# Layer B's chunk inverse: 16x16 diagonal blocks solved on VectorE in place of three doubling levels on TensorE, and the first convolution tap on ScalarE

## The chip, the cores and the metric

The program runs on one core of a Trainium2 chip. Its time is the device time of one execution in microseconds. The kernel before was run three times: 2187.85, 2191.17 and 2193.52 us, so its median is 2191.17 us. The core has five engines that run side by side, each through its own list of instructions in order: TensorE (PE, its weight loads shown apart as PEld), VectorE (DVE), ScalarE (ACT), GpSimd (POOL) and SyncE (SP), which issues the large DMAs. They wait for each other through semaphores only.

## The reference, cut to what matters

The program is one inference step of a two-layer trunk. Layer A is a windowed attention, layer B a gated delta rule; the change touches layer B alone, for the prompt of 1024 tokens. Layer B has 8 heads of width 128. Its chunked delta rule is

```python
proj = h @ w_in                                   # q, k, v, gates
conv = xpad[:, 0:T] * conv_w[0]                   # 4 taps along the tokens
for wi in range(1, CONV_W):
    conv = conv + xpad[:, wi:wi + T] * conv_w[wi]
q, k, v = split(silu(conv));  q = l2norm(q) * SCALE;  k = l2norm(k)
lmat = where(strict, einsum('nbhik,nbhjk->nbhij', kb, kc) * decay, 0.0)
sol = triangular_solve(lmat, rhs, left_side=True, lower=True, unit_diagonal=True)
u, w = sol[..., :dv], sol[..., dv:]
aqk = einsum('nbhik,nbhjk->nbhij', qc, kc) * decay
# scan over the chunks
v_new = u_i - w_i @ S
o_i   = qg_i @ S + aqk_i @ v_new
S     = S * exp(gl_i) + kdec_i.T @ v_new
```

The kernel works with chunks of 128 tokens, so each head has 8 chunks, and the triangular solve is done with the explicit inverse of a 128x128 unit lower triangular matrix per chunk.

## The kernel before, in words

Layer B is a loop over 16 groups, `G` from 0 to 15. A group is one half of one head: 4 chunks of 128 tokens, handled side by side. After the 16 groups comes a 17th pass that only finishes the last group. Each pass has 16 slots, `s` from 0 to 15. In each slot every engine does, in this order of its own code, a step of the inverse of group `G` (`matrix_step`), a step of the scan over chunks of the group before (`chunk_step` for `G-1`), and pieces of later work. TensorE also has units of the projection `h @ w_in` in each slot: one unit (`unit`) is one 128x128 by 128x352 product, which the trace shows as two instructions of L2089. The list `slots` says how many units stand ahead of the chunk step in a slot and how many behind it. In groups 0 to 12 there are 36 units a group, in group 13 there are 20, in group 14 there are 16.

The scan takes four rounds of three steps, "a", "b" and "c" (`RSLOT`), one round per chunk, in slots 0 to 2, 4 to 6, 8 to 10 and 12 to 14. Step a multiplies keys and queries with the state (`ks`, `qs`); VectorE turns `ks` into a right side `r_sb`. Step b multiplies the inverse with it (`tr`); ScalarE copies that to `vn`. Step c makes the output and the state's update (`av`, `su`); VectorE adds both (L2569, L2576).

The inverse is built by doubling. `LT` is the strict matrix with its decay, masked for the whole group. Slot 0 spreads the decay exponents over a tile (`rl`, `ra`), ScalarE takes the exponentials (`exps`, L2349), slot 2 has the products `kk` and `qk`, which VectorE multiplies in (L2513). Then VectorE makes a first approximation of the inverse of the 32x32 diagonal blocks, which is right within 2x2 blocks, in `MTd` (L2518, L2522); slot 3 transposes it on TensorE (`m`) and ScalarE copies it to `Md` (L2411). Slots 4 to 15 hold six levels `k` = 1 to 6 of two products each: `x{k}` at the even slot, `zz{k}` (or `zt6`) at the odd one. Level `k` joins blocks of size 2 to the power of k to blocks twice as large. Levels 1 to 4 work within the 32x32 diagonal blocks: `x` is 16 small products, `zz` is 32 (`to_blocks`, L2163; a product is two instructions in the trace). Level 5 is 16 and 16 small products, level 6 is `to_tiles` (L2155). VectorE reads each result out of its bank: L2532 and L2542 for levels 1 to 4, L2537 and L2549 for level 5, L2539 and L2553 for level 6. After level 4, GpSimd spreads the 32x32 blocks into the wide tiles `M_half` and `MT` (`spread_diagonals`, L2719), and VectorE waits for that (semaphore `spread`) before it reads out `zz5`.

Later groups' inputs are made meanwhile. VectorE convolves q, k and v of group `G+2` (`conv`, i = 0, 1, 2, each with 4 taps: L2444 for the first, L2446 for the other three), at the slots of `conv_at`. ScalarE applies silu to each (`silu`, L2325) at the slots of `silu_at`, and GpSimd then squares q and k (`squares`, L2705), each behind its own silu. GpSimd's own order in a pass is: convolution of sample tokens, output scaling, `squares(G + 2)`, `spread_diagonals(G)`.

## Time and profile before

| | |
|---|---|
| median of three runs | 2191.17 us (2187.85 to 2193.52) |
| span of the profiled execution | 2184.1 us |
| PE busy | 2144.2 us, 98% of the span |
| DVE busy | 937.9 us, 43% |
| ACT busy | 663.6 us, 30% |
| POOL busy | 456.1 us, 21% |
| L2163, the small products, on PE | 7680 instructions, 1121.1 to 1705.7 us |

The profiled execution has no time of its own on the page; its span, from the first to the last instruction, is 7.1 us below the median of the runs, and what lies around the span is the launch. A matmul's busy time overlaps that of the next, so the cost of a run of matmuls is read from the start of the run to the start of the next run, not from its busy time. In the timeline, a row is a run of like instructions, with the time of its first start, its length, its count, and in brackets the idle time of the engine ahead of it.

### The profile page before, as it was taken

The page shows a single profiled execution, that of the slowest core. Times are in us where ns is not written, and L with a number is a line of the kernel's source. Part 1 is how long each engine was busy: PE and PEld are TensorE (multiplying, and loading weights), DVE is VectorE, ACT ScalarE, POOL GpSimd, SP SyncE. Part 2 cuts the span into 40 slices and gives each one's busy share as a digit, 9 for nine tenths or more (in the row PEclk, how much of TensorE's full clock was granted, in tenths as well). Part 3 has the DMA queues.
Part 4 walks back from the last instruction along what each step waited for, and adds up shares of the span by engine and source line. Part 5 has one row for each costly group of instructions (what it writes and reads, how often), then busy time and mean ns, then how long its engine had stood idle before and what let it go on. Part 6 is the DMA issues. An engine that isn't in the chain of part 4 may idle for free.

```text
span 2184.1 us, 46735 instructions
## 1 busy us (share of the span) xinstructions
PE 2144.2 (98%) x19630; PEld 1530.3 (70%) x19630; DVE 937.9 (43%) x2431; ACT 663.6 (30%) x1589; POOL 456.1 (21%) x642
## 2 busy tenths in 40 slices
PE   8999999999999999999999999999999999999998
PEld 6888888888888876554667666676666666665444
DVE  5244453354344344322355555655556233333252
ACT  4122321312222131311234443444344344542101
POOL 0512241242123205000132322322321210020000
PEclk9999999999999999999999999999999999999999
DMA  7412211212221166666012212222110172114451
GB/s 233 153 39 71 76 38 34 78 45 66 59 59 42 32 210 231 216 208 213 22 66 84 68 73 84 68 75 81 60 52 14 45 275 91 39 64 146 133 169 53
DMA packets 210278, 210.99 MB, mean 97 GB/s; under 512 B 14262, under 2 KB 181654, under 8 KB 209151
## 3 DMA queue, kind: packets, MB, share of 16 engines
q1 hardware_dynamic: 198070, 148.27, 22.6%
q0 software_dynamic: 12000, 59.73, 7.1%
q8 instruction: 158, 2.59, 0.5%
q14 instruction: 50, 0.40, 0.1%
HBM read 179.56 MB, written 68.23 MB: 113 GB/s over the span
## 4 chain that ended last, share of the span: by engine, by line
PE 50%; DVE 0%; ACT 0%; issue 0%; DVEq 0%
PE bank L2089 19%; PE bank L2803 8%; PE bank L3293 7%; PE bank L2147 4%; PE bank L2163 4%; PE bank L2145 2%; PE bank L2155 1%; PE bank L2819 1%; PE bank L2828 1%; PE bank L3271 1%; PE bank L3304 0%; PE bank L2178 0%; PE bank L3200 0%; PE bank L3177 0%; PE bank L2811 0%
## 5 line engine op out<-in xcount | busy, mean ns | idle before, releaser
L885 PE MATMUL bank<-arena 128*128 128x256 f32 (+1 forms) x2688 | 631.7, 386 | 0.0
L885 PEld LDWEIGHTS bank<-arena 128*128 128x128 f32 x2688 | 494.5, 190 | 75.3
L2089 PE MATMUL bank<-arena 128*128 128x352 f32 x1296 | 469.2, 474 | 1.1 <-issue 1.0
L2089 PEld LDWEIGHTS bank<-arena 128*128 128x128 f32 x1296 | 213.9, 190 | 59.5 <-issue 1.8
L2803 PE MATMUL bank<-arena 128*128 128x352 f32 x576 | 176.4, 459 | 0.0
L3293 PE MATMUL bank<-arena 128*128 128x512 f32 x360 | 167.5, 599 | 0.0
L2147 PEld LDWEIGHTS bank<-arena 128*128 128x128 f32 x864 | 125.1, 191 | 38.7 <-issue 2.4
L2803 PEld LDWEIGHTS bank<-arena 128*128 128x128 f32 x576 | 106.6, 190 | 53.3
L2163 PEld LDWEIGHTS bank<-arena 32*32 32x32 f32 x7680 | 78.9, 105 | 90.5 <-issue 39.2
L1339 POOL TENSOR_TENSOR arena<-arena 128x272 f32<-128x272 f32 (+1 forms) x48 | 31.4, 655 | 508.1 <-ACT arena L1059 488.1
L2147 PE MATMUL bank<-arena 128*128 128x128 f32 x864 | 131.1, 277 | 2.0 <-issue 1.8
L1321 POOL TENSOR_TENSOR arena<-arena 128x512 f32<-128x512 f32 x96 | 122.7, 1278 | 10.7 <-POOL arena L1321 0.9
L1658 PE MATMUL bank<-arena 128*128 128x512 f32 x248 | 118.7, 602 | 1.7 <-DMA arena<-in_w_out_a 1.6
L2446 DVE SCALAR_TENSOR_TENSOR arena<-arena 128x512 f32<-128x512 f32 x144 | 116.0, 806 | 1.2
L3293 PEld LDWEIGHTS bank<-arena 128*128 128x128 f32 x360 | 64.4, 189 | 70.4 <-issue 70.4
L2163 PE MATMUL bank<-arena 32*32 32x16 f32 (+1 forms) x7680 | 97.0, 183 | 3.9 <-issue 2.9
L922 PE MATMUL bank<-arena 128*128 128x128 f32 x396 | 79.3, 276 | 8.4 <-ACT arena L1094 7.2
L1167 DVE COPY arena<-bank 128x256 f32<-128x256 f32 (+1 forms) x208 | 78.7, 383 | 14.0 <-PE bank L922 14.0
L1094 ACT ACTIVATE arena<-arena 128x256 f32<-128x256 f32 (+1 forms) x128 | 59.7, 466 | 82.3 <-DVE arena L1183 74.5
L922 PEld LDWEIGHTS bank<-arena 128*128 128x128 f32 x396 | 53.2, 141 | 29.8 <-ACT arena L1094 8.4
L2711 POOL TENSOR_TENSOR arena<-arena 128x512 f32<-128x512 f32 x16 | 21.0, 1313 | 245.6 <-DVE arena L2486 245.6
L2368 ACT ACTIVATE arena<-arena 128x128 f32<-128x128 f32 x64 | 25.7, 402 | 150.7 <-DVE arena L2569 114.4
(426 smaller groups left out, 2709.3 us busy)
## 6 DMA issues: line engine op xcount, KB each, us to landing
arena<-in_w_in_a SPq DMA_DIRECT2D x48, 512.0 KB, 5.2
arena<-in_w_in_b SPq DMA_DIRECT2D x40, 512.0 KB, 3.9
arena<-in_cache_win_k SPq DMA_DIRECT2D x48, 256.0 KB, 5.3
arena<-in_cache_win_v SPq DMA_DIRECT2D x48, 256.0 KB, 4.2
out<-arena SPq DMA_DIRECT2D x40, 256.0 KB, 3.3
arena<-in_w_mem_kv SPq DMA_DIRECT2D x16, 512.0 KB, 8.2
arena<-in_cache_mem_k SPq DMA_DIRECT2D x32, 256.0 KB, 4.2
arena<-in_cache_mem_v SPq DMA_DIRECT2D x32, 256.0 KB, 4.1
```

The source lines that it names most:

```text
L885: m = nc.tensor.matmul(o[:, 0:hi - lo], w, y, start=k == 0 and i in (0, 1, 3, 5), stop=k == KH - 1, skip_group_check=i in (2, 4, 6))
L922: m = nc.tensor.transpose(tB[e % 2][:, c * P:(c + 1) * P], src, ident)
L1094: nc.scalar.activation(pr[:, x % 2, c:256], sS[:, x % 2, c:256], ACT.Exp, bias=nm, accum_out=l).then_inc(p_done, 1)
L1167: nc.vector.tensor_copy(dst, tB[e % 2][:, lo:lo + w]).then_inc(t_read, 1)
L1321: nc.gpsimd.tensor_tensor(*v).then_inc(w_sums, 1)
L1658: i = nc.tensor.matmul(bank[BY0 + half][:, :], brT[:, k, n * P:(n + 1) * P], wo_a(k)[:, half * 512:(half + 1) * 512], start=j == 0, stop=j ...
L2089: m = nc.tensor.matmul(bank[j % 3][:, 0:PART], ring.slots[:, (B1 + b) % RING, k, :], part_in(k, part_), start=k == 0, stop=k == KD - 1)
L2147: m = nc.tensor.matmul(o[:, c * P:(c + 1) * P], l, r, start=True, stop=True)
L2163: m = nc.tensor.matmul(o[quarter(i), lo:lo + r.free_size()], l, r, start=True, stop=True)
L2446: x = nc.vector.scalar_tensor_tensor(out=dst, in0=src, scalar=cw, in1=dst, op0=ALU.mult, op1=ALU.add)
L2803: m = nc.tensor.matmul(bank[part_][:, 0:PART], ring.slots[:, (B2 + b) % RING, k, :], part_in(k, part_), start=k == 0, stop=k == KD - 1)
L3293: m = nc.tensor.matmul(bank[BY0 + half][:, :], brT[:, k, n * P:(n + 1) * P], wo_b(k)[:, half * 512:(half + 1) * 512], start=j == 0, stop=j ...
```

## The change

The levels 1 to 3 of the inverse go away from TensorE, and so does the transpose `m`. Slot 1 now has the products `kk` and `qk`, slot 2 the transposes of k and v (before it was the other way round). Behind `kk`, VectorE picks the 16x16 diagonal blocks out of `LT` (`picked`). In slots 3 to 8 it solves them: `base_rows` sets `Md` to the identity and transposes a broadcast of `picked` into 2048 columns (`spread_rows`), `base_step` runs 15 times, each a multiply and a subtract that wait for one another, and `base_turned` transposes `Md` into `MTd`. TensorE goes on with level 4 at slot 10. The 36 units of a group are dealt out anew over the slots. The first tap of the convolution of groups 2 and later is done by ScalarE (`first_tap`), the taps 1 to 3 stay on VectorE in slots 1 to 3, 9 to 11 and 13 to 15, and the three silus stand at slots 7, 12 and 15 in each group. GpSimd's order in a pass is as before.

```diff
-    slots = [[(1, 2)] * 4 + [(1, 1)] * 12] * (NG_ - 3) + [[(1, 2)] * 4 + [(0, 1)] * 8 + [(0, 0)] * 4]
+    full = [(1, 2), (1, 1), (1, 1)] + [(1, 2)] * 6 + [(1, 1)] + [(1, 1), (0, 1)] * 3
+    slots = [full] * (NG_ - 3) + [[(1, 2)] * 4 + [(0, 1)] * 8 + [(0, 0)] * 4]
-    PREP = {0: ("rl", "ra"), 1: ("kt", "vt"), 2: ("kk", "qk"), 3: ("m",)}
+    PREP = {0: ("rl", "ra"), 1: ("kk", "qk"), 2: ("kt", "vt")}
+    LEVEL_AT = 2 + 2 * FIRST_LEVEL
+    BASE_STEPS = {3: 1, 4: 3, 5: 3, 6: 3, 7: 2, 8: 3} if FIRST_LEVEL == 4 else {3: 1, 4: 2, 5: 2, 6: 2}
-    conv_at = [{1 + w + 4 * i + 3 * (i == 2): (i, w) for i in range(3) for w in range(CW)},
-               {w + 4 * i: (i, w) for i in range(3) for w in range(CW)}]
-    silu_at = [{7: 0, 9: 1, 15: 2}, {7: 0, 8: 1, 12: 2}]
+    TAP_AT = {0: 0, 8: 1, 12: 2}
+    conv_at = {s + w: (i, w) for s, i in TAP_AT.items() for w in range(1, CW)}
+    silu_at = {7: 0, 12: 1, 15: 2}
...
+        def first_tap(g, i):
+            h, gr = g // 2, g % 2
+            act.wait_ge(pr_, NPB * h + (2 * i + 2 if gr == 0 else 7 + i))
+            nc.scalar.activation(qkvT[:, h % 2, i, gr * 512:(gr + 1) * 512], xpad[:, i, gr * 512:gr * 512 + 512],
+                                 ACT.Copy, scale=cwT[:, 0, i * HB + h:i * HB + h + 1]).then_inc(tap, 1)
...
+                            nc.vector.tensor_tensor(picked[q].rearrange("p c j b -> p c b j"),
+                                                    LT[q, :, q].rearrange("p c (b j) -> p c b j", j=BASE),
+                                                    mats[q, M_HSEL, 4:4 + NBASE].unsqueeze(1).unsqueeze(3)
+                                                    .to_broadcast([32, 4, NBASE, BASE]), ALU.mult).then_inc(base, 1)
...
+        def base_rows(G):
+            dve.wait_ge(base, NBS * G + 4)
+            nc.vector.tensor_copy(Md, mats[:, M_HSEL, 64:96].unsqueeze(1).to_broadcast([P, 4, 32]))
+            nc.vector.transpose(spread_rows.rearrange("p (a b e) -> p a b e", b=NBASE, e=BASE),
+                                picked.rearrange("p c j b -> p (c j) b").unsqueeze(3)
+                                .to_broadcast([P, 4 * BASE, NBASE, BASE])).then_inc(base, 1)
+        def base_step(G, n):
+            j = BASE - 1 - n
+            done = NBS * G + 5 + 2 * n
+            rows_ = spread_rows.rearrange("p (c j b e) -> p c j b e", c=4, j=BASE, b=NBASE)[:, :, j, :, 0:j]
+            m = Md.rearrange("p c (b e) -> p c b e", e=BASE)
+            t = below.rearrange("p (c b) x -> p c b x", c=4)[:, :, :, 0:j]
+            dve.wait_ge(base, done)
+            nc.vector.tensor_tensor(t, rows_, m[:, :, :, j:j + 1].to_broadcast([P, 4, NBASE, j]), ALU.mult).then_inc(base, 1)
+            dve.wait_ge(base, done + 1)
+            nc.vector.tensor_tensor(m[:, :, :, 0:j], m[:, :, :, 0:j], t, ALU.subtract).then_inc(base, 1)
+        def base_turned(G):
+            dve.wait_ge(base, NBS * (G + 1))
+            nc.vector.transpose(flat(MTd), flat(Md)).then_inc(mt0, 1)
```

ScalarE, a group with even `G`, from the first silu (slot 7) to the third (slot 15), before. L2325 is silu, L2360 the copy of `qs`, L2363 the copy of `tr`, L2368 the square of an output, L2310, L2314 and L2315 copies of finished projection pieces.

```order
L2325 ACTIVATE arena<-arena 128x512
L2360 ACTIVATE arena<-bank,arena 128x128
L2363 COPY arena<-bank 128x128
L2310 COPY arena<-bank 128x352
L2325 ACTIVATE arena<-arena 128x512
L2368 ACTIVATE arena<-arena 128x128
L2360 ACTIVATE arena<-bank,arena 128x128
L2363 COPY arena<-bank 128x128
L2314 COPY arena<-bank 128x320
L2315 COPY arena<-bank 128x8x4
L2368 ACTIVATE arena<-arena 128x128
L2325 ACTIVATE arena<-arena 128x512
```

The same stretch of ScalarE in the changed kernel. L2332 is silu, L2338 the first tap, L2374 the copy of `qs`, L2377 of `tr`, L2382 the square, L2317, L2321 and L2322 the pieces.

```order
L2332 ACTIVATE arena<-arena 128x512
L2374 ACTIVATE arena<-bank,arena 128x128
L2317 COPY arena<-bank 128x352
L2338 ACTIVATE arena<-arena 128x512
L2377 COPY arena<-bank 128x128
L2382 ACTIVATE arena<-arena 128x128
L2374 ACTIVATE arena<-bank,arena 128x128
L2321 COPY arena<-bank 128x320
L2322 COPY arena<-bank 128x8x4
L2332 ACTIVATE arena<-arena 128x512
L2338 ACTIVATE arena<-arena 128x512
L2377 COPY arena<-bank 128x128
```

The second silu (k) moved from ahead of the fourth round's copy of `qs` (slot 12) to behind it, and two taps joined the list.

VectorE, from behind the second read-out of `kk` and `qk`, in slots 3 to 5, before. L2446 is a convolution tap of the three, L2444 the first tap, L2532 and L2542 the read-outs of `x1` and `zz1`, L2563 the right side `r_sb`, L2485 and L2486 and L2462 small factors.

```order
L2446 SCALAR_TENSOR_TENSOR arena<-arena 128x512 x2
L2532 TENSOR_TENSOR arena<-bank,arena 128x32x2
L2563 SCALAR_TENSOR_TENSOR arena<-bank,arena 128x128
L2444 TENSOR_SCALAR arena<-arena 128x512
L2542 TENSOR_TENSOR arena<-arena,bank 128x2x32x2
L2485 RECIPROCAL arena<-arena 128x4
L2486 TENSOR_TENSOR arena<-arena 128x4
L2462 RECIPROCAL arena<-arena 128x2x4
```

VectorE in the changed kernel from slot 3 on. L2574 and L2575 are `base_rows`, L2587 and L2589 a base step, L2461 a convolution tap, L2603 the right side.

```order
L2574 COPY arena<-arena 128x128
L2575 STREAM_TRANSPOSE arena<-arena 128x2048
L2587 TENSOR_TENSOR arena<-arena 128x8x15
L2589 TENSOR_TENSOR arena<-arena 128x8x15
L2461 SCALAR_TENSOR_TENSOR arena<-arena 128x512
L2603 SCALAR_TENSOR_TENSOR arena<-bank,arena 128x128
L2587 TENSOR_TENSOR arena<-arena 128x8x14
L2589 TENSOR_TENSOR arena<-arena 128x8x14
L2587 TENSOR_TENSOR arena<-arena 128x8x13
L2589 TENSOR_TENSOR arena<-arena 128x8x13
```

The read-outs of levels 1 to 3 and the first taps are gone from VectorE, and the wide transpose and the first base steps stand ahead of and behind the right side `r_sb` of the second round.

## Rows read from the trace of the kernel before

**Rows 1.** Page, part 1: each engine's busy time and share of the span.
```profile
PE 2144.2 (98%) x19630; PEld 1530.3 (70%) x19630; DVE 937.9 (43%) x2431; ACT 663.6 (30%) x1589; POOL 456.1 (21%) x642
```
**Rows 2.** Busy time by stretch: one full group, group 13, groups 1 to 12.
```profile
core 0: us, PE busy (x) PEld busy (x) DVE busy (x) ACT busy (x) POOL busy (x), PEclk, DMA share, GB/s
1381.39:1420.24 38.85, 38.85 (x722) 26.95 (x721) 23.61 (x62) 17.34 (x46) 17.46 (x40) 1.00 0.25 78
1617.54:1651.28 33.74, 32.10 (x697) 22.77 (x696) 23.64 (x62) 16.79 (x45) 15.65 (x35) 1.00 0.25 67
1142.77:1617.54 474.77, 469.03 (x8658) 325.46 (x8657) 267.89 (x710) 197.31 (x501) 132.91 (x268) 1.00 0.20 71
```
**Rows 3.** Timeline of PE within one group: a unit, norm sums, slots 4 and 5.
```profile
1350.32 0.76 PE L2089 MATMUL bank<-arena 128*128 128x352 f32 x2
1350.91 0.38 PE L2147 MATMUL bank<-arena 128*128 128x128 f32 x2
...
1356.80 0.71 PE L2178 MATMUL bank<-arena 128*32 128x1 f32 x64
...
1359.41 0.44 PE L2163 MATMUL bank<-arena 32*32 32x16 f32 x32
1359.78 0.86 PE L2089 MATMUL bank<-arena 128*128 128x352 f32 x2
1360.48 0.61 PE L2147 MATMUL bank<-arena 128*128 128x128 f32 x4
1360.92 0.76 PE L2089 MATMUL bank<-arena 128*128 128x352 f32 x2
1361.61 0.73 PE L2163 MATMUL bank<-arena 32*32 32x16 f32 x64
1362.27 0.86 PE L2089 MATMUL bank<-arena 128*128 128x352 f32 x2
```
**Rows 4.** Timeline of DVE, same group: dependent small operations, a tap, level 5.
```profile
1368.40 0.17 DVE L2475 TENSOR_TENSOR arena<-arena 128x4 f32<-128x4 f32 x1
1368.60 0.17 DVE L2476 SCALAR_TENSOR_TENSOR arena<-arena 128x4 f32<-128x4 f32 x1
1379.93 0.88 DVE L2549 TENSOR_SCALAR arena<-bank 32x128 f32<-32x128 f32 x3 [0.49 <-PE bank L2163]
```
**Rows 5.** Groups of instructions by shape, 1101 to 1715 us.
```profile
L2513 DVE TENSOR_TENSOR arena<-arena,bank 128x512 f32<-128x512 f32 x32 | 21.9, 684 | 24.4 <-PE bank L2147 24.4
L2444 DVE TENSOR_SCALAR arena<-arena 128x512 f32<-128x512 f32 x44 | 21.5, 488 | 0.0
L2518 DVE TENSOR_TENSOR arena<-arena 32x128 f32<-32x128 f32 x64 | 18.4, 288 | 1.2
L2532 DVE TENSOR_TENSOR arena<-bank,arena 128x64 f32<-128x64 f32 x64 | 14.2, 223 | 54.9 <-PE bank L2163 54.9
```
**Rows 6.** Timeline of ACT, same group: a copy of `qs`, a piece, a silu.
```profile
1361.12 0.37 ACT L2360 ACTIVATE arena<-bank,arena 128x128 f32<-128x128 f32 x1 [1.76 <-PE bank L2147]
...
1373.06 0.45 ACT L2310 COPY arena<-bank 128x352 f32<-128x352 f32 x1 [0.33 <-PE bank L2089]
1373.41 0.63 ACT L2325 ACTIVATE arena<-arena 128x512 f32<-128x512 f32 x1
```
**Rows 7.** Timeline of POOL, same group: squares of k, then the spread.
```profile
1374.12 1.04 POOL L2705 TENSOR_TENSOR arena<-arena 128x512 f32<-128x512 f32 x1 [3.30 <-ACT arena L2325]
1376.31 1.64 POOL L2719 TENSOR_TENSOR arena<-arena 128x256 f32<-128x256 f32 x2 [1.14 <-DVE arena L2542]
```
**Rows 8.** Timeline of PE in layer A: two gaps.
```profile
792.66 0.49 PE L961 MATMUL bank<-arena 128*128 128x128 f32 x2 [1.51 <-DVE arena L1167]
794.70 0.48 PE L922 MATMUL bank<-arena 128*128 128x128 f32 x1 [1.56 <-ACT arena L1094]
```
**Rows 9.** Busy time and granted clock there, columns as in rows 2.
```profile
793.00:794.00 1.00, 0.14 (x2) 0.00 (x0) 0.29 (x1) 1.00 (x1) 0.94 (x2) 0.74 1.12 290
795.00:800.00 5.00, 4.62 (x13) 3.63 (x13) 1.95 (x6) 0.60 (x2) 0.00 (x0) 0.50 0.34 79
```

More of the change, by code:

```diff
@@ L40 @@
 LEVELS = 7
+FIRST_LEVEL = 4
+BASE = 1 << FIRST_LEVEL
 HALF = TOK // 2
@@ L1895, in build @@
     MTd, Md = (sb[:, small_at + o:small_at + o + P].rearrange("p (c e) -> p c e", e=32) for o in (0, P + 16))
[L1896 to L1901 removed]
+    X = {k: upper[:, P * (k - 1):P * k].rearrange("p (c e) -> p c e", e=32) for k in range(FIRST_LEVEL, LEVELS - 1)}
+    NBASE = 32 // BASE
+    picked = upper[:, 0:P].rearrange("p (c j b) -> p c j b", j=BASE, b=NBASE)
+    below = upper[:, P:2 * P].rearrange("p (a x) -> p a x", x=BASE)
+    qsq, ksq = (upper[:, 640 + 512 * i:1152 + 512 * i].rearrange("p (c e) -> p c e", e=P) for i in range(2))
+    M_half = upper[:, 1664:1920].rearrange("p (c e) -> p c e", e=P // 2)
+    X_last = upper[:, 1920:2176].rearrange("p (c e) -> p c e", e=P // 2)
+    spread_rows = upper[:, 2176:2176 + 4 * BASE * 32]
     junk_s, junk_p = take(P), take(1)
@@ L1950, in p_names @@
     def p_names(s):
-        if s < 4:
-            return PREP[s]
+        if s < LEVEL_AT:
+            return PREP.get(s, ())
         k, x = level_of(s)
@@ L1963, in r_names @@
         return {"a": (f"ks{c}", f"qs{c}") if c else (), "b": (f"tr{c}",), "c": (f"av{c}", f"su{c}")}[x]
-    reader_of = lambda n: "act" if n in ("m", "ss") or n[:2] in ("qs", "tr") else "dve"
+    reader_of = lambda n: "act" if n == "ss" or n[:2] in ("qs", "tr") else "dve"
     work = [(0, "ss")]
@@ L1985, in build @@
     (pd, pr_, wk, rd_act, rd_dve, cvd, sild, sqd, hdv, hda, exd, mt0, onm, sqo, fac, tails, sqrt_o, cstep, xzero,
-     cvs, spread) = (
+     cvs, spread, base, tap) = (
         sem(f"b_{n}") for n in (
@@ L2212, in matrix_step @@
                 pe.wait_ge(sild, 3 * (G + 1))
+                to(G, "kk", [(ch(k_, c), ch(k_, c)) for c in cs])
+                to(G, "qk", [(ch(k_, c), ch(q, c)) for c in cs])
+            elif s == 2:
                 to(G, "kt", [(ch(k_, c), None) for c in cs])
                 to(G, "vt", [(ch(v, c), None) for c in cs])
-            elif s == 2:
-                to(G, "kk", [(ch(k_, c), ch(k_, c)) for c in cs])
-                to(G, "qk", [(ch(k_, c), ch(q, c)) for c in cs])
-            elif s == 3:
-                pe.wait_ge(mt0, G + 1)
-                to_blocks(G, "m", [(i, 32 * n, MTd[quarter(i), n, :], ident[quarter(i), quarter(i)])
-                                   for n in range(4) for i in range(4)])
-            else:
+            elif s >= LEVEL_AT:
                 k, x = level_of(s)
@@ L2225, in matrix_step @@
                 if x == "x":
-                    readout(pe, G, "m" if k == 1 else f"zz{k - 1}")
+                    if k == FIRST_LEVEL:
+                        pe.wait_ge(mt0, G + 1)
+                    else:
+                        readout(pe, G, f"zz{k - 1}")
                     if k < LEVELS - 2:
@@ L2408, in _ @@
                         exps(G, "ra", AT, GR[G % 2][0])
-                    elif s == 3:
-                        b = left(act, G, "m")
-                        nc.scalar.copy(flat(Md), b[:, 0:P]).then_inc(rd_act, 1)
                 if s == AT_ROOTS:
@@ L2424, in _ @@
                     norm_logs(G + 1)
-                if G + 2 < NG_ and s in silu_at[G % 2]:
-                    silu(G + 2, silu_at[G % 2][s])
+                if G + 2 < NG_ and s in silu_at:
+                    silu(G + 2, silu_at[s])
+                if G + 2 < NG_ and s in TAP_AT:
+                    first_tap(G + 2, TAP_AT[s])
     @block.vector
@@ L2435, in conv @@
             h, gr = g // 2, g % 2
-            if w:
+            if w == 1 and g > 1:
+                dve.wait_ge(tap, 3 * (g - 2) + i + 1)
+            elif w:
                 after(dve, cstep, stepped[0])
@@ L2661, in _ @@
                     factors(G + 1)
-                if G + 2 < NG_ and s in conv_at[G % 2]:
-                    conv(G + 2, *conv_at[G % 2][s])
+                if G < NG_ and s in BASE_STEPS:
+                    before = sum(n for t, n in BASE_STEPS.items() if t < s)
+                    if not before:
+                        base_rows(G)
+                    for n in range(before, before + BASE_STEPS[s]):
+                        base_step(G, n)
+                    if s == BASE_END:
+                        base_turned(G)
+                if G + 2 < NG_ and s in conv_at:
+                    conv(G + 2, *conv_at[s])
         out_factors(NG_ - 1)
@@ L2728, in _ @@
         pool.wait_ge(gev, 2)
-        for k in range(1, LEVELS - 2):
+        for k in range(FIRST_LEVEL, LEVELS - 2):
             nc.gpsimd.memset(X[k], 0.0).then_inc(xzero, 1)
```

36 lines of the change are left out of this document (13 added, 23 removed).

## The prediction

> **What bounds the kernel now.** I read the page's busy shares first: TensorE is busy for 98% of the span [rows 1]. Then busy time by stretch. Groups 1 to 12 of layer B take 474.8 us, 39.6 us each, and TensorE has only 5.7 us without work in them; within one of them, from 1381.39 us, there is no gap at all, while VectorE is busy for 23.6 of 38.85 us [rows 2]. So in these groups each microsecond that TensorE is spared is gained, as long as nothing else becomes late. Last I read the timelines of one group on four engines, to see what each result waits for.
>
> **What goes from TensorE.** From start to start, the run of 32 instructions of an `x` (1359.41 to 1359.78) takes 0.37 us, and I take the same for `m`, which has as many; the run of 64 (a `zz`, 1361.61 to 1362.27) takes 0.66 us. Around them stand projection units. The two instructions of a unit take 0.70 us behind a small run (1359.78 to 1360.48) and 0.59 us between large ones (1350.32 to 1350.91), so I put 0.10 us of changeover on each side of an `x` or `zz`, 0.2 a run, and none for `m`, which has another small run behind it [rows 3]. Removed per group: 4 x 0.37 + 3 x 0.66 + 6 x 0.2 = 4.66 us. If nothing else were late, 16 groups would save 75 us.
>
> **What comes to VectorE.** The transpose, the copy and the base steps have no counterpart in the trace, but their form has. A dependent tiny operation starts 0.20 us behind the one before and lasts 0.17 [rows 4]; 64 columns take 0.223, 128 take 0.288, 512 take 0.684 us [rows 5], so a length of N columns costs 0.16 us + 1.04 ns x N, and waiting for the one before 0.03 us. The 30 operations of the base steps have 8j columns with j from 15 to 1, twice, together 1920 columns: 30 x 0.19 + 1920 x 0.00104 = 7.7 us. The wide transpose of 2048 columns: at the same slope 0.16 + 2.13 = 2.3 us; the bounds are 1.2 us (two columns a step, as the first tap's 512 columns in 0.488 us nearly do) and 4.5 us (half the rate); I take 2.3, since every row of VectorE with fp32 read from two places has this slope. The copy and the last transpose are 0.5 us, the four picks 4 x 0.288, as the four operations of L2518 they replace. Away go 3 x 0.223 + 3 x 0.288, one L2522 of 0.29 and three first taps, 1.5 us. Net +7.0 us: VectorE comes to about 30.6 us of a group of 34 to 38. ScalarE gains three taps, each at most the 0.63 us of a silu of that size, and loses a small copy; it is busy for 17.3 of 38.85 us [rows 2, 6], and that is hidden.
>
> The Trainium skill (Vector Engine (DVE) Microarchitecture Reference, 3.8 The reshape front-end) says that the transpose keeps one element per cycle and lane, the value I took; no row of this trace shows a transpose. The same page (5.2 Measured stream behaviour) says that a destination which hops every element streams at 1.71 to 2.5 ns a column and not 1.05. The picks write with a step of two words, so by it the four would last an estimated 0.35 to 0.75 us longer a group; L2518 wrote densely, and no row bears on it.
>
> Is VectorE late with that? I lay one group out in time from the start of `rl` on TensorE. A product of 128x128 takes 0.22 us there (`ks` and `qs` 0.45, 1360.48 to 1360.92), a transpose I put at half, a unit at 0.59, the norm sums L2178 at 0.64 [rows 3]. Up to the end of the second round's `ks` and `qs` (slot 4) stand: `rl` and `ra` 0.87, `kk` and `qk` 1.78, `kt` and `vt` 0.87, three pairs of scan products 1.35, a `tr` 0.22, the norm sums 0.64, 11 units 6.5 with 0.2 of changeover: 12.4 us. Three more units, and `tr` of slot 5 wants the right side `r_sb` at 14.2. VectorE begins `kk` at about 4.2; then follow, start to start, `kk` 0.7, picks 1.1, `qk` 0.6, tap 0.7, `kt` and `vt` 1.2, the two results of `av` and `su` 0.45, tap 0.7, copy and wide transpose 2.4, first step 0.6, tap 0.7: it is at 13.4, and `r_sb` stands at 13.7. Slack 0.5 us. Next round: TensorE has 12 units, `tr`, `av`, `su`, `ks`, `qs` to 20.6, two more units, four transposes and a unit to its `tr` at 22.9; VectorE has base steps of 1.8, 1.6, 1.5 and 0.9 us, small factors of 1.9 in all, two results 0.45, and ends `r_sb` at 22.0. The last steps and the turn, 1.5 us, end at 23.5; TensorE wants `MTd` for level 4 at 23.7. So the steps just fit, with slacks of 0.2 to 0.9 us; for what doesn't, I allow 0.2 us a group.
>
> **What is late next.** `zz5` may only be read out behind GpSimd's spread; GpSimd does that behind its squares of k, and these wait for the silu of k. That silu moves from slots 8 and 9 to slot 12, behind the copy of the fourth `qs`. Times from the start of that `ks` on TensorE: ScalarE's copy of `qs` begins 0.64 us on (1360.48 to 1361.12) and lasts 0.37. Each second group, a piece's copy follows when its unit has ended, 1.26 us on (0.45 and a busy time of 0.76, then latency), and takes 0.35 until the silu begins; so the silu begins at 1.0 or 1.6 [rows 3, 6]. Then silu 0.63, latency 0.08, squares 1.04, 0.08, spread 1.64, 0.05, read-out of `zz5` 0.88, 0.05 [rows 4, 6, 7]: 4.45 us. `x6` can begin at 5.45 or 6.05 us. TensorE has 2.5 us of work for that time (`ks` and `qs` 0.45, a unit 0.69, `zz5` 0.38, `tr` 0.32, a unit 0.69). It waits 2.95 or 3.55 us in each of groups 0 to 13, mean 3.2. In the kernel before, the spread ended at 1377.95 and the read-out began at 1379.93, so that path had 2 us to spare [rows 4, 7]. In TensorE's queue behind `x6` stand the last scan step, the units of slots 14 and 15 and the next group; nothing passes it.
>
> **The sum.** Groups 1 to 12: 12 x (4.66 - 3.2 - 0.2) = 15 us gained. Group 0 has no scan between its steps, so VectorE's base steps take TensorE's wait as well: 4.66 - 1.7 - 1.8, about 1 gained. Group 13 has 20 units (33.7 us before [rows 2]); VectorE with convolution and base steps is the longer, TensorE waits in rounds 2 and 3 and again for the spread; laid out by slots it takes 2.5 us more than before. Groups 14 and 15, without units enough to cover 10 us of base work, 1 us more together. Net -12.5 us against the profiled span of 2184.1, and the same off the median 2191.2 of the runs (the span lies 7.1 below it): 2178.7. To that I add 2.3 us for one fall of the clock, next.
>
> **Rivals.** 1. *TensorE's clock falls in the new wait.* In layer A two gaps of 1.51 and 1.56 us stand 2 us apart, and the granted clock goes from 1.00 to 0.50 at their end, where it still is from 795 to 800 us: 1.2 GHz over 4.62 us of busy time, 2.3 us lost [rows 8, 9]. The new wait has as much idle time in one piece; the 5.7 us of shorter gaps in groups 1 to 12 left the clock at 1.00 [rows 2]. If all 14 waits did so: +32 us, 2211. The row has one case after two gaps with work between, mine is one gap: I put one wait in fourteen into the forecast and 0.13 on most of them. The Trainium skill (TensorE: Matmul & The Clock Gate, Part 1) says that the throttled state is the default and activity releases it; by that rule the fall is likelier than my one in fourteen, and the time would be that of this rival. 2. *The VectorE chain is longer* (wide transpose at 4.5 us, or strided picks and short rows at less than full rate). It decides from 0.5 us on: beyond that the right side `r_sb` of the second round is late in each group. With 2.2 us more: 12 x 1.7 + 3 x 2.2 = 27 us, so 2191.2 - 12.5 + 27 = 2206, slower. For it speaks that nothing shows the transpose; against it, that all fp32 rows have one slope. 3. *The spread isn't late*, or by much less, since GpSimd would get to it sooner than I think: 12 x (4.66 - 0.2) = 54 us gained, 2137; halfway, 2160. For it: the whole wait is read from orders, no row shows it; against: each link has a row. 4. *Work goes but nothing is gained* (many small waits of 1.3 us a group, between cases): 2190.
>
> **Chances.** Forecast, 2172 to 2185: 0.42. Rival 1: 0.13. Rival 2: 0.18. Rival 3: 0.14. Rival 4: 0.13. Three runs of this kernel lie 0.26% apart, so 0.3% (6.6 us, from 2184.6 to 2197.8) is what a measurement can tell from no change. Faster: nearly all of the forecast, and rival 3: 0.53. Same: rival 4 and the edges: 0.2. Slower: rivals 1 and 2 but for their edges: 0.27. The range that leaves a fifth out goes from 2150 to 2208; the forecast's own range is 2172 to 2185.
>
> **What would show it.** The profile after should have 2560 instructions in place of the 7680 of L2163, PE idle of 2.9 to 3.5 us just ahead of the successor of L2155 (`x6`), released by VectorE's read-out of `zz5`, and VectorE's idle ahead of that read-out released by GpSimd's second spread operation. The wide transpose should last 2.3 us, a base operation 0.17 to 0.29. A group should take 37.8 us. I am wrong if PE's idle sits at `tr` of slots 5 or 9 (VectorE late), if a group has PEclk below 1, or if `x6` waits less than 2 us.

## The result: slower, against the forecast

The changed kernel takes 2220.39 us (median of 4 runs, 2209.91 to 2224.32), the kernel before 2189.68 us (4 runs, 2187.85 to 2193.52). The ratio is 1.0126, with a 95% interval of 1.0099 to 1.0153: 1.3% slower. I had forecast 2181 us and a range from 2150 to 2208, so size and sign are both wrong. The profiled execution took 2219.07 us, with a span of 2217.0. Only 2.1 us lie around the span there, so most of the 7.1 us by which the profiled span of the kernel before lay under its median was a difference between executions, and not the launch.

The page's busy shares, which answer to [rows 1]:

```profile
PE 2106.1 (95%) x14510; PEld 1505.6 (68%) x14510; DVE 1045.5 (47%) x2805; ACT 681.8 (31%) x1615; POOL 448.6 (20%) x639
```

TensorE has 5120 instructions fewer, as the change says. It is busy for 38 us less and yet the span is 33 us longer: what was taken from it came back as idle time, and some of the rest ran more slowly. Busy time by stretch shows both. The two stretches are groups 2 to 12 and group 13, each from the `x6` of one group to the `x6` of the next; they answer to [rows 2].

```profile
core 0: us, PE busy (x) PEld busy (x) DVE busy (x) ACT busy (x) POOL busy (x), PEclk, DMA share, GB/s
1185.01:1635.67 450.66, 399.53 (x4425) 279.78 (x4425) 319.70 (x909) 195.67 (x484) 112.46 (x233) 0.95 0.19 67
1635.67:1677.61 41.94, 33.37 (x374) 23.04 (x374) 29.19 (x83) 17.11 (x43) 13.60 (x32) 0.83 0.20 53
```

In the first stretch, 11 groups, TensorE is idle for 51 us where it had 5.7 us in twelve groups before (4.41 of the 51 are one stretch for which the trace shows no cause, at 1341 us). A group lasts 41.0 us on average, against 39.6. The granted clock is 0.95 where it was 1.00.

Two waits stand in every full group. The timeline of PE around one group, only pieces with idle time ahead of them (in brackets, with what ended it):

```profile
1395.18 1.07 PE L2163 MATMUL bank<-arena 64*32 64x64 f32 x16 [3.43 <-DVE arena L2562]
1425.76 0.44 PE L2171 MATMUL bank<-arena 32*32 32x16 f32 x32 [1.17 <-DVE arena L2594]
1435.87 0.64 PE L2163 MATMUL bank<-arena 64*32 64x64 f32 x16 [2.80 <-DVE arena L2562]
```

L2163 is `x6`, behind VectorE's read-out of `zz5`. L2171 is the first product of level 4, behind the turn of the base blocks (L2594). The chain of waits ahead of the first `x6` of these lines names each link:

```profile
1390.39 0.43 ACT arena L2321
1390.82 0.09 ACT arena L2322
1390.91 0.53 ACT arena L2332
1391.44 0.07 issue
1391.51 1.04 POOL arena L2753
1392.55 1.60 POOL arena L2767 x2
1394.20 0.05 issue
1394.25 0.28 DVE arena L2562
```

So: the copies of a finished piece (L2321, L2322), silu of k (L2332), GpSimd's squares (L2753), GpSimd's spread (L2767), VectorE's read-out. No first tap (L2338) stands in the chain. The work on `zz5` itself had ended before TensorE's wait of 3.43 us began. The piece at 1395.18 also tells of the clock: the same 16 instructions take 1.07 us there and 0.64 at 1435.87. Busy time and clock around that wait, columns as above, answer to [rows 9]:

```profile
1392.00:1393.00 1.00, 0.00 (x0) 0.00 (x0) 0.00 (x0) 0.20 (x2) 1.00 (x2) 1.00 0.94 269
1393.00:1394.00 1.00, 0.00 (x0) 0.00 (x0) 0.00 (x0) 0.00 (x0) 1.00 (x2) 0.69 0.56 168
1395.18:1400.00 4.82, 4.82 (x31) 3.18 (x33) 2.33 (x5) 0.49 (x2) 2.63 (x8) 0.50 0.03 8
1400.00:1401.00 1.00, 1.00 (x16) 0.80 (x13) 0.41 (x2) 0.00 (x0) 0.00 (x0) 0.90 0.16 45
```

Here the clock goes to 1.2 GHz (0.50) within the wait itself and stays there for some 5 us of work behind it. Most of the falls are shorter and come later: at the wait that ends at 1226.03 us the clock is 1.00 in the wait and 0.51 over the 3.47 us of work behind it, and behind the one that ends at 1266.00 us there is 1.0 us of work at 1.00 before it falls.

```profile
1222.60:1226.03 3.43, 0.00 (x1) 0.01 (x1) 0.91 (x4) 0.45 (x2) 3.34 (x7) 1.00 0.51 150
1226.03:1229.50 3.47, 3.47 (x23) 2.80 (x24) 1.41 (x4) 0.19 (x1) 2.63 (x8) 0.51 0.04 12
```

A fall comes at 12 of the 14 waits for `x6`; the two without (they end at 1435.87 and 1596.25 us) are both of 2.80 us. In slices of 20 us from 1180 to 1600 us, 9 of 21 show a clock of 0.93 or less. The lowest of them, 0.66, holds two falls, and one of these goes with the idle stretch of 4.41 us. Two intervals that both end with a wait of 3.43 us differ by 1.6 us with and without a fall at their start (41.0 and 39.4 us).

VectorE's new operations, by shape, 1140 to 1580 us (instructions, then busy us and mean ns):

```profile
L2575 DVE STREAM_TRANSPOSE arena<-arena 128x2048 f32<-128x2048 f32 x11 | 25.3, 2301 | 0.0
L2526 DVE TENSOR_TENSOR arena<-arena 32x128 f32<-32x128 f32 x44 | 12.5, 284 | 1.4
L2589 DVE TENSOR_TENSOR arena<-arena 128x88 f32<-128x88 f32 x11 | 10.0, 906 | 0.4
L2587 DVE TENSOR_TENSOR arena<-arena 128x16 f32<-128x16 f32 x10 | 5.6, 557 | 0.3
L2587 DVE TENSOR_TENSOR arena<-arena 128x88 f32<-128x88 f32 x11 | 2.2, 203 | 0.0
```

The wide transpose takes the 2.3 us I had put, the picks (L2526) 0.284 us. But one base step of 88 columns takes 906 ns where the other of the same width takes 203, and steps of 16 and 24 columns average 0.55 us (one of the two is slow in each group, in turn). The timeline shows what stands beside them:

```profile
1416.61 1.03 POOL L2759 TENSOR_TENSOR arena<-arena 128x512 f32<-128x512 f32 x1 [3.48 <-DVE arena L2501]
1416.78 0.97 DVE L2589 TENSOR_TENSOR arena<-arena 128x88 f32<-128x88 f32 x1
...
1423.64 1.04 POOL L2753 TENSOR_TENSOR arena<-arena 128x512 f32<-128x512 f32 x1 [2.19 <-ACT arena L2332]
1423.78 0.94 DVE L2587 TENSOR_TENSOR arena<-arena 128x16 f32<-128x16 f32 x1
```

Each slow step ends with a GpSimd operation that began just before it. L2759 scales the outputs, L2753 squares q. The trace of the kernel before already had this, and I had not looked for it: a convolution tap of 128x512, 0.74 us by itself, takes 1.21 to 1.44 us where it meets GpSimd's squares, in 15 cases, and ends each time 0.55 us behind them. A read-out from a bank beside the same kind of operation (L2569) is not held. In the kernel before:

```profile
1369.78 1.04 POOL L2705 TENSOR_TENSOR arena<-arena 128x512 f32<-128x512 f32 x1 [5.45 <-PE bank L2147]
1369.94 1.43 DVE L2446 SCALAR_TENSOR_TENSOR arena<-arena 128x512 f32<-128x512 f32 x1
...
1374.12 1.04 POOL L2705 TENSOR_TENSOR arena<-arena 128x512 f32<-128x512 f32 x1 [3.30 <-ACT arena L2325]
1374.44 0.29 DVE L2569 TENSOR_TENSOR arena<-bank,arena 128x128 f32<-128x128 f32 x1 [0.75 <-PE bank L2147]
```

That made two suspects beside the spread: the clock, and these held steps.

### The profile page after: what moved, and what is told of

Its sections match the earlier page's. It is cut to its first block, busy times and chain, and to the rows that moved or that the text cites. A ratio compares the mean times of both kernels' runs of the same rounds, so it can differ in the third digit from the quotient of the medians.

```text
span 2217.0 us, 36777 instructions
## 1 busy us (share of the span) xinstructions
PE 2106.1 (95%) x14510; PEld 1505.6 (68%) x14510; DVE 1045.5 (47%) x2805; ACT 681.8 (31%) x1615; POOL 448.6 (20%) x639
## 4 chain that ended last, share of the span: by engine, by line
PE 34%; DVE 13%; ACT 2%; POOL 2%; issue 1%; DVEq 0%
PE bank L2097 9%; PE bank L2851 8%; PE bank L3341 7%; DVE arena L2589 2%; PE bank L2155 2%; DVE arena L2587 2%; DVE arena L2575 2%; DVE arena L2461 1%; PE bank L2171 1%; PE bank L2163 1%; POOL arena L2767 1%; DVE arena L2521 1%; DVE arena L2535 1%; ACT L2351 1%; PE bank L2153 1%
## 5 line engine op out<-in xcount | busy, mean ns | idle before, releaser
L887 PEld LDWEIGHTS bank<-arena 128*128 128x128 f32 x2688 | 494.5, 190 | 75.3
L2097 PE MATMUL bank<-arena 128*128 128x352 f32 x1296 | 462.3, 480 | 0.1
L2097 PEld LDWEIGHTS bank<-arena 128*128 128x128 f32 x1296 | 226.5, 196 | 74.0 <-issue 1.8
L2851 PE MATMUL bank<-arena 128*128 128x352 f32 x576 | 176.4, 459 | 0.0
L2155 PEld LDWEIGHTS bank<-arena 128*128 128x128 f32 x864 | 130.8, 201 | 57.6 <-DVE arena L2603 13.6
L2155 PE MATMUL bank<-arena 128*128 128x128 f32 x864 | 139.6, 289 | 13.9 <-DVE arena L2603 8.2
L2851 PEld LDWEIGHTS bank<-arena 128*128 128x128 f32 x576 | 106.6, 190 | 53.3
L1323 POOL TENSOR_TENSOR arena<-arena 128x512 f32<-128x512 f32 x96 | 122.7, 1278 | 10.8 <-POOL arena L1323 0.9
L3341 PEld LDWEIGHTS bank<-arena 128*128 128x128 f32 x360 | 64.4, 189 | 70.4 <-issue 70.4
L2461 DVE SCALAR_TENSOR_TENSOR arena<-arena 128x512 f32<-128x512 f32 x144 | 108.6, 754 | 0.7
L2382 ACT ACTIVATE arena<-arena 128x128 f32<-128x128 f32 x64 | 25.7, 402 | 211.9 <-DVE arena L2609 191.5
L924 PE MATMUL bank<-arena 128*128 128x128 f32 x396 | 79.3, 276 | 8.4 <-ACT arena L1096 7.2
L2753 POOL TENSOR_TENSOR arena<-arena 128x512 f32<-128x512 f32 x32 | 33.5, 1048 | 202.6 <-ACT arena L2332 169.4
L924 PEld LDWEIGHTS bank<-arena 128*128 128x128 f32 x396 | 53.2, 141 | 29.8 <-ACT arena L1096 8.4
L1058 ACT COPY arena<-bank 128x272 f32<-128x272 f32 (+1 forms) x48 | 18.3, 380 | 166.7 <-PE bank L887 166.7
L2589 DVE TENSOR_TENSOR arena<-arena 128x120 f32<-128x120 f32 (+14 forms) x240 | 64.9, 271 | 8.2
```

The source lines that it names most:

```text
L887: m = nc.tensor.matmul(o[:, 0:hi - lo], w, y, start=k == 0 and i in (0, 1, 3, 5), stop=k == KH - 1, skip_group_check=i in (2, 4, 6))
L924: m = nc.tensor.transpose(tB[e % 2][:, c * P:(c + 1) * P], src, ident)
L1323: nc.gpsimd.tensor_tensor(*v).then_inc(w_sums, 1)
L2097: m = nc.tensor.matmul(bank[j % 3][:, 0:PART], ring.slots[:, (B1 + b) % RING, k, :], part_in(k, part_), start=k == 0, stop=k == KD - 1)
L2155: m = nc.tensor.matmul(o[:, c * P:(c + 1) * P], l, r, start=True, stop=True)
L2461: x = nc.vector.scalar_tensor_tensor(out=dst, in0=src, scalar=cw, in1=dst, op0=ALU.mult, op1=ALU.add)
```

## The experiments

The theory after the traces: the wait at `x6` costs about 44 us (14 waits, mean 3.1), the clock that falls in it 20 to 26, the wait at level 4 about 13. Rival theories: the base steps on VectorE are simply too much; or the first tap on ScalarE pushes silu of k out and so makes the wait (the chain above speaks against it, since no tap is in it). Eight kernels were run, in two sets and on two chips: e1 to e4, where the kernel before took 2190.89 us, and e5 to e8, where it took 2188.6. e1 was not run again in the second set, so a difference of a few us between it and e5 to e8 is best taken from the ratios to the kernel before, with their intervals.

**e1_spread_first**: on GpSimd, the spread of this group ahead of the squares of the group after next.

```diff
+            spread_diagonals(G)
             squares(G + 2)
-            spread_diagonals(G)
```

> The changed kernel with one edit: in GpSimd's list of a pass, the spread of the 32x32 blocks stands ahead of the squares of group G+2. Theory (the spread is late because it stands behind the squares, which wait for the silu of k in slot 12; TensorE's idle time before x6, 3.43 or 2.80 us in turn, then also lets the clock fall): the spread follows the read-out of zz4 in slot 11, the idle time before x6 goes (0 to 0.3 us), PEclk stays at 1.00 in the full groups, and the wait before level 4 (1.15 us) stays. 12 full groups and group 13 gain 3.1 + 1.3 us each: 2219 - 57 = about 2162 us, which is below the kernel before (2190). Rival (VectorE as a whole is too full, and the wait before x6 is only where its lateness shows): the wait moves to other places, and the time stays above 2200. A second reading in the same trace: if a base step of VectorE is held up by a GpSimd operation on SBUF that runs beside it, the slow step at 24 and 16 columns (508 and 462 ns) goes to 0.19 us, since the squares no longer stand there, and the one at 88 columns (885 ns) stays.

Measured: 2140.58 us (2138.67 to 2149.11), ratio to before 0.9783 [0.9759, 0.9806]. It is 2.2% faster than the kernel before, and 80 us faster than the changed kernel. Ten groups of its trace, from level 4 to level 4:

```profile
1203.48:1556.58 353.10, 346.73 (x4020) 243.63 (x4020) 284.63 (x826) 177.41 (x440) 115.53 (x224) 1.00 0.22 79
```

A group takes 35.3 us at full clock, and TensorE is idle for 0.6 us of it. The wait at `x6` is gone, the one at level 4 is down from 1.15 to 0.40 us. I had expected 2162. Some 10 us of the 21 more are the squares of q, which no longer run beside the last base steps (the 16 columns take 176 ns), so that the wait at level 4 fell, where I had left it at 1.15 us; the other half is not broken down. This is also what rival 3 of the prediction priced, the spread not late, at 2137 us.

**e2_silu_11**: silu of k one slot earlier, nothing else.

```diff
-            silu_at = {7: 0, 12: 1, 15: 2}
+            silu_at = {7: 0, 11: 1, 15: 2}
```

> The changed kernel with one edit: the second silu (k) stands in slot 11 in place of 12, ahead of the fourth copy of qs. Theory: it can begin when the tap of slot 11 ends, some 2 us earlier than now, so the spread ends 2 us earlier, TensorE waits 0.6 to 1.2 us before x6 instead of 2.8 to 3.43, and the clock does not fall: 13 groups gain about 2.1 + 1.3 us, 2219 - 45 = about 2175 us. Rival (the squares and the silu have nothing to do with it): no change, 2219.

Measured: 2167.0 us (2165.57 to 2173.92), 0.9894 [0.9877, 0.991]. The rows of `x6` and level 4 on PE, 1140 to 1580 us (the last columns are idle time before them, and what ended it):

```profile
L2163 PE MATMUL bank<-arena 64*32 64x64 f32 x384 | 15.7, 222 | 12.0 <-DVE arena L2562 12.0
L2171 PE MATMUL bank<-arena 32*32 32x16 f32 x1120 | 13.6, 180 | 12.3 <-DVE arena L2594 12.3
```

The wait at `x6` is 1.03 us a group in place of 3.1, 14 x 2.1 = 30 us less. The time falls by 53. The rest goes with the clock, which is 1.00 in nearly all full groups: waits of 1.0 and 1.2 us leave it alone. Its one fall between 1180 and 1600 us goes with an idle stretch of 4.44 us, ahead of a small product, that has no cause in the trace. The wait at level 4 is as it was.

**e3_before_silu_12**: the kernel before, with silu of k in slot 12 in every group, and nothing else of the change but one thing that came with it: in groups with odd `G`, silu of v moves from slot 12 to slot 15, as it does in the change.

```diff
-    silu_at = [{7: 0, 9: 1, 15: 2}, {7: 0, 8: 1, 12: 2}]
+    silu_at = [{7: 0, 12: 1, 15: 2}, {7: 0, 12: 1, 15: 2}]
```

> The kernel before with one edit: the second silu (k) stands in slot 12 in every group, in place of slot 9 or 8; nothing else of the change is in it. Theory: the same chain (fourth qs copy, silu, squares, spread, read-out of zz5) ends 5.5 to 6.0 us behind the start of the fourth ks; TensorE has 3.1 us of work in that time here, so it waits 2.4 to 2.9 us before x6 in 14 groups, and the clock falls in some: 2190 + 14 x (2.65 + 0 to 1.6) = 2227 to 2250 us. Rival (what costs is VectorE's added work, the base steps): 2190, unchanged.

Measured: 2228.35 us (2224.02 to 2230.45), 1.0173 [1.0155, 1.0191]. The slots of the silus alone make the old kernel 37 us slower:

```profile
L2155 PE MATMUL bank<-arena 64*32 64x64 f32 x352 | 15.3, 231 | 21.5 <-DVE arena L2549 21.5
```

L2155 is `x6` there. It waits 2.09 or 2.21 us in twelve groups and 3.98 us in group 13, together 30 of the 37 us. In groups with even `G` silu of v stayed where it was, and the wait is as long there to within 0.12 us, so it is silu of k that makes it. The clock falls behind some of these waits: the slices of 20 us from 1140 to 1620 us show 0.91 in 5 of 24, four of them at a wait for `x6` and one, at 1341 us, behind an idle stretch of 1.58 us that has no cause in the trace.

**e4_fillers**: the changed kernel, and on TensorE, just ahead of its wait for `x6`, four products of 128x128 by 128x352 whose result nobody reads.

```diff
+    o = bank_free(G, f"x{k}")
+    for _ in range(FILLERS):
+        nc.tensor.matmul(o[:, 0:PART], ident, part_in(0, 0), start=True, stop=True)
     readout(pe, G, f"zz{k - 1}")
```

> The changed kernel with one addition: ahead of the wait for zz5, in groups 0 to 13, TensorE does 4 products of 128x128 by 128x352 (8 instructions, 2.36 us) into the bank that x6 overwrites afterwards; the result is the same. They fit into the idle time of 2.8 to 3.43 us and delay nothing. Theory (the fall of the clock behind the wait costs 1.6 us in most groups): PEclk stays at 1.00, the matmuls behind x6 run at full rate, and 2219 falls by 15 to 25 us, to 2194 to 2204. Rival (the low clock only covers time that is lost anyway): 2219, unchanged, or a little longer.

Measured: 2193.05 us (2190.71 to 2201.46), 1.0016 [1.0005, 1.0027]. TensorE gets work that is of no use, `x6` still begins when the spread lets it (behind the four products it waits another 0.43 or 1.06 us for the read-out of `zz5`), and the kernel is 27 us faster than without; I had expected 15 to 25. A slice of 20 us that holds one wait of each kernel, first the changed one:

```profile
1300.00:1320.00 20.00, 16.57 (x168) 12.13 (x169) 10.19 (x24) 8.24 (x22) 8.01 (x18) 0.91 0.21 61
```

```profile
1300.00:1320.00 20.00, 18.93 (x183) 13.74 (x182) 15.57 (x33) 9.19 (x24) 10.31 (x25) 1.00 0.18 50
```

The clock is at 1.00 in all slices from 1180 to 1600 us. So this prices the falls, at 27 us by the medians and 24 by the two ratios, whose intervals don't meet. It may be a few us too much: the two profiled executions are 23 us apart, and about 3 of these are an idle stretch without a shown cause, of 4.41 us in one and of 1.41 in the other. The changed kernel's own row agrees: a clock of 0.95 over 450.66 us is an estimated 23 us, a part of it while TensorE idled. The rest of the way to e1 is 52 us; the idle times that e1 takes away are 44 (`x6`) and 14 x 0.75 = 10 (level 4).

**e5_scale_late**: e1, and GpSimd's scaling of the outputs behind the spread; for that, the turning of the outputs is read in slot 15.

```diff
-    AT_SS, AT_ROOTS, AT_INV, AT_LOGS, AT_FACTORS, AT_OT = 3, 4, 5, 6, 7, 9
+    AT_SS, AT_ROOTS, AT_INV, AT_LOGS, AT_FACTORS, AT_OT = 3, 4, 5, 6, 7, 15
-            if G > 1:
-                scale_outputs(G - 2)
             spread_diagonals(G)
+            if G > 1:
+                scale_outputs(G - 2)
             squares(G + 2)
```

> This kernel is the changed one with spread_diagonals of this group ahead of the squares of the group after next on GpSimd (2140.6 us so far, full group about 35.0 us), and beside that GpSimd's scaling of the outputs stands behind the spread, and the turning of the outputs on TensorE is read in slot 15 and not 9. In the trace of that kernel the 128x88 base steps on VectorE take 885 ns on average where their neighbours of like width take about 210, and GpSimd's scaling runs beside them. Theory: a GpSimd operation on SBUF holds up a VectorE step of the base. Then 128x88 falls to about 0.21 us, the wait of TensorE before level 4 falls from 0.40 to 0 to 0.1 us, and the time to about 2134 us (13 x 0.4 to 0.7 less). Rival: the width 88 itself, or what follows it, is slow: 128x88 stays at 0.88 and the time at 2140.

Measured: 2138.98 us (2136.88 to 2146.21), 0.9765 [0.9741, 0.9789]. The step of 88 columns, first in e1, then here (1100 to 1750 us):

```profile
L2589 DVE TENSOR_TENSOR arena<-arena 128x88 f32<-128x88 f32 x16 | 14.2, 885 | 0.5
```

```profile
L2589 DVE TENSOR_TENSOR arena<-arena 128x88 f32<-128x88 f32 x16 | 4.0, 251 | 0.5
```

The theory on the held step is right: without the scaling beside it, it takes 251 ns. The theory on the time is not. The interval overlaps that of e1, and a group still takes 35.0 us. The wait at level 4 is still 0.22 or 0.41 us. The trace shows where the 0.63 us went, and it was my own second edit that spent them. VectorE's read-out of the turned outputs (L2506) came with the move to slot 15 and stands ahead of the last tap of v there; silu of v (L2332) waits for that tap, the exponentials (L2363) come behind silu, and the read-out of `kk` behind them. VectorE and ScalarE at the start of a group with odd `G`, first in e1 (where `x6` of the group before begins at 1421.87 us), then here (1423.24 us):

```profile
1424.96 0.42 DVE L2566 TENSOR_SCALAR arena<-bank 64x256 f32<-64x256 f32 x1
1425.30 0.73 DVE L2461 SCALAR_TENSOR_TENSOR arena<-arena 128x512 f32<-128x512 f32 x1
1426.06 0.63 ACT L2332 ACTIVATE arena<-arena 128x512 f32<-128x512 f32 x1 [1.53 <-DVE arena L2461]
1429.35 0.69 DVE L2521 TENSOR_TENSOR arena<-arena,bank 128x512 f32<-128x512 f32 x1 [1.89 <-ACT arena L2363]
```

```profile
1426.90 0.75 DVE L2506 TENSOR_SCALAR arena<-bank,arena 128x512 f32<-128x512 f32 x1
1427.57 0.75 DVE L2461 SCALAR_TENSOR_TENSOR arena<-arena 128x512 f32<-128x512 f32 x1
1428.35 0.63 ACT L2332 ACTIVATE arena<-arena 128x512 f32<-128x512 f32 x1 [2.15 <-DVE arena L2461]
1431.61 0.69 DVE L2521 TENSOR_TENSOR arena<-arena,bank 128x512 f32<-128x512 f32 x1 [2.09 <-ACT arena L2363]
```

Silu begins 4.19 us behind that `x6` in e1 and 5.11 here, the read-out of `kk` at 7.48 and 8.37. From there to the end of `base_turned` VectorE takes 19.95 us in e1 and 19.33 here. So VectorE begins 0.9 us later, wins back 0.6, and level 4 is no earlier. In groups with even `G` it begins some 0.4 us later, and the wait falls to 0.22.

**e6_tap_back**: e1 with the first tap back on VectorE, and none on ScalarE.

```diff
-                if G + 2 < NG_ and s in TAP_AT:
-                    first_tap(G + 2, TAP_AT[s])
-    conv_at = {s + w: (i, w) for s, i in TAP_AT.items() for w in range(1, CW)}
+    conv_at = {s + w: (i, w) for s, i in TAP_AT.items() for w in range(CW)}
```

> The changed kernel with the spread ahead of the squares (2140.6 us), and the first tap of the convolution back on VectorE: no multiplication of it on ScalarE. It prices the ScalarE part of the change alone. Theory (VectorE sets when level 4 begins): about 1.5 us per group more on VectorE, a third of it ahead of level 4, so the wait of 0.40 us there grows to 0.8 to 0.9 us and the time to about 2147 us. Rival (VectorE has room for it): 2140, no change. Second rival: silu of k, which stood behind the tap on ScalarE, comes earlier and gains a little, 2136.

Measured: 2147.86 us (2139.01 to 2154.05), 0.9795 [0.9763, 0.9828]; the interval overlaps that of e1. Of the idle times of PE, 1140 to 1580 us:

```profile
L2163 PE MATMUL bank<-arena 64*32 64x64 f32 x416 | 16.7, 219 | 4.4 <-DVE arena L2558 4.4
L2171 PE MATMUL bank<-arena 32*32 32x16 f32 x1152 | 14.0, 180 | 4.4 <-DVE arena L2590 4.4
```

The wait at level 4 is as in e1 (0.40 us), against my expectation; `x6` waits 0.35 us in a group. The second part of the change, the tap on ScalarE, is worth 0 to 7 us and can't be told from nothing by these runs. My theory had the places of the taps wrong: none of the three first taps (slots 0, 8 and 12) stands between VectorE's read-out of `kk` and `base_turned`, which are 19.95 us apart as in e1. The one of slot 0 falls into VectorE's idle time ahead of that read-out, 2.02 or 1.89 us in e1 and 1.62 or 1.49 here.

**e7_one_step**: e1 with 14 of the 15 column steps left out, so that it does not compute the inverse. It prices them.

```diff
         def base_step(G, n):
+            if n == BASE - 2:
-            dve.wait_ge(base, done)
+                dve.wait_ge(base, NBS * G + 5)
...
```

> The changed kernel with the spread ahead of the squares (2140.6 us), with 14 of the 15 column steps of the 16x16 base left out: what it computes is not the inverse. It shows what the time would be if the base cost VectorE nearly nothing. Theory: VectorE ends last only by a little in the full groups (0.40 us before level 4) and by more in the last three groups: 13 x 0.4 + 15 to 20 us less, 2115 to 2120 us. Rival: VectorE doesn't set the end anywhere now: within 3 us of 2140.

Measured: 2117.12 us (2115.47 to 2119.68), 0.9659 [0.9635, 0.9683]. No idle time is left at level 4. The 14 steps cost 23 us by the medians (27 by the ratios): 13 x 0.4 = 5 in the full groups, and the rest mostly where too few units are left to cover them. PE there, first in e1 (1580 to 1700 us), then here (1560 to 1680 us):

```profile
L2155 PE MATMUL bank<-arena 128*128 128x128 f32 x177 | 34.2, 321 | 14.1 <-DVE arena L2603 7.7 <-DVE arena L2616 5.2 <-DVE arena L2521 0.6
```

```profile
L2155 PE MATMUL bank<-arena 128*128 128x128 f32 x200 | 33.2, 292 | 4.9 <-DVE arena L2604 3.2 <-ACT arena L2377 1.4 <-issue 0.2
```

With that idle time goes a part of the clock. The same two stretches:

```profile
1580.00:1700.00 120.00, 104.89 (x1029) 72.28 (x1029) 67.37 (x219) 45.86 (x119) 14.43 (x22) 0.84 0.07 20
```

```profile
1560.00:1680.00 120.00, 113.73 (x1187) 80.85 (x1186) 57.28 (x153) 53.81 (x139) 27.62 (x47) 0.97 0.16 44
```

A clock of 0.84 in place of 0.97 over 120 us is an estimated 16 us; the profiled execution of e1 was its slowest, 8.5 us above the median, so in its other runs this is probably less.

**e8_base8**: e1 with blocks of 8x8 at the base and level 3 back on TensorE.

```diff
-FIRST_LEVEL = 4
+FIRST_LEVEL = 3
```

> The changed kernel with the spread ahead of the squares (2140.6 us), with a base of 8x8 blocks (7 column steps on VectorE) and level 3 of the inverse back on TensorE. TensorE gets about 1.4 us per group more in full groups (+20 to 22 us), VectorE loses the eight widest steps; the wait of 0.40 us before the first level goes (-5 us) and the last three groups get shorter. Theory (TensorE's own work sets a full group): about 2150 us. Rival (VectorE's chain sets it): below 2135 us.

Measured: 2147.2 us (2144.06 to 2150.35), 0.98 [0.9771, 0.9829].

```profile
L2171 PE MATMUL bank<-arena 32*32 32x16 f32 x2304 | 28.0, 180 | 0.0
```

The wait before the first level is gone, in place of it stand 14 us more of small products (28.0 against 14.0 for e1 in the same 440 us). The sum is 6.6 us more than e1 by the medians. The intervals overlap, so blocks of 16 and of 8 can't be told apart here; 2147 is near the 2150 of the theory, without telling it from no difference, and the rival, below 2135, is out. The four picks of a group are slower here, 381 ns against 284:

```profile
L2526 DVE TENSOR_TENSOR arena<-arena 32x128 f32<-32x128 f32 x64 | 24.4, 381 | 2.1
```

## Why the prediction was wrong, step by step

**TensorE's removed work: right.** I had 4.66 us a group. In e1 a group has 35.3 us with 0.6 idle, before it had 39.6 with 0.5 [rows 2]: 4.4 us less work.

**VectorE's added work: right in its parts, wrong in its surroundings.** The transpose took 2.30 us for the 2.3 put from the slope of [rows 5], the picks 0.284 for 0.288, the undisturbed steps 0.17 to 0.28. The rule of the Trainium skill on a destination that hops (Vector Engine (DVE) Microarchitecture Reference, 5.2) does not show at the step used here: the picks write with a step of two words and are no slower than L2518 was, which wrote densely [rows 5]. In e8, where they write with a step of four words, they take 381 ns, 97 more for 128 columns, which is the page's direction; their rows are shorter there as well, and the runs don't tell the two apart. What I had not seen, though the taps of the kernel before show it, is that two steps a group are held by a GpSimd operation: the one of 88 columns for 0.65 us (906 less the 251 of e5), and one of 16 or 24 for about 0.75 (0.94 less some 0.18). "For what doesn't [fit], I allow 0.2 us a group": it was 1.15. e1 takes away the squares of q beside the steps and brings it to 0.40; e5 shows the hold for the scaling too, but its edit spent what that freed, so what the held step of 88 columns costs is not measured. Over 14 groups this term was short by 13 us.

**The spread is late: right, place, cause and size.** I had 2.95 and 3.55 us in turn; it was 2.80 and 3.43 (2.23 once, behind the idle stretch of 4.41 us, and 3.66 and 3.79 in groups 0 and 13). e3 shows the cause from the other side: the slot of silu of k makes the wait without any of VectorE's base work.

**The fall of the clock: this step failed.** "I put one wait in fourteen into the forecast", 2.3 us. It was the likeliest outcome of most of the waits, and e4 prices it: 27 us by the medians, 24 by the ratios. Rival 1 was the true case, and I had it at 2211 us with a chance of 0.13. The reasoning behind the small chance was that the only row had two gaps with work between [rows 8, 9] and mine was one. But those two gaps were 3.07 us together, no more than mine in one piece, so the row gave no ground for one in fourteen. Nor did the clock fall at their end, as I wrote: it was at 0.74 from 793 to 794 us [rows 9], inside the second gap. I also had the Trainium skill's rule at hand (TensorE: Matmul & The Clock Gate, Part 1: the throttled state is the default and activity releases it), said that by it the fall was likelier, and gave it no weight. The traces here agree with the rule's direction: the clock falls in the wait or up to 1.2 us behind it in 12 of 14 cases, and useless work in place of idling keeps it up.

**The last three groups: too small.** Group 13 became 8.2 us longer (41.94 against 33.74 of [rows 2]), for 2.5 put; group 14 took 6.4 us longer, for about 1. Group 13 has the `x6` wait, of 3.79 us; both have waits at `tr` and `ks` behind VectorE of 1.3 to 2.4 us, and a clock of 0.83 in group 13 and 0.86 in group 14. e7 shows how much the column steps have to do with it.

From the forecast to the result: 2181 + 25 (clock) + 13 (level 4) = 2219, measured 2220. That this closes to 1 us is luck, since it leaves nothing for the last groups: the clock falls there in e4 too, so e4's 27 us don't hold their part. By stretches, from `x6` to `x6`, the two profiled spans differ like this (put without the 2.3 us for one fall of the clock):

| | put | measured |
|---|---|---|
| up to the `x6` of group 0 | about -1 | +3.6 us |
| groups 1 to 12 | -15 | +14.5 us |
| group 13 | +2.5 | +8.2 us |
| groups 14 and 15 | +1 | +6.6 us |
| together | -12.5 | +32.9 us |

Of the 29.5 us between put and measured in groups 1 to 12, level 4 is 12 x 0.95 = 11 and the clock some 20, by its rows; smaller terms of both signs make up the difference.

**What stays open.** What level 4 would wait with the held step gone and the turned outputs left in slot 9; no run has the one without the other. What the idle stretches without a shown cause are. Nor is it shown why the clock falls behind some waits of 2.1 to 3.4 us and not behind others of the same length.

## What to carry to other kernels

Taking work from the engine that bounds a kernel makes it wait where it didn't, and on TensorE such a wait is priced twice: the wait itself and the slow microseconds behind it (here 44 and 27 us), so a forecast with it should carry the clock's fall as its main case. Look at what the helper engine has queued ahead of the one operation that the bound engine wants: two lines swapped on GpSimd turned this change from 1.3% slower into 2.2% faster. When small dependent operations go to VectorE, see what GpSimd runs in the same stretch, since it can hold one of them up for longer than it would last.
